# A macaron decoder step on one core: gate and up columns of both feed-forward layers in pairs, by seven half-size products

**Profiler page.** The page is one execution under the profiler, slowest core; times in us unless marked ns, Lnnn a source line. Parts: engine busy times, 40 slices in busy tenths (PEclk is TensorE's granted clock), DMA queues, the critical chain, the costliest instruction groups (busy, mean ns, idle before and its releaser), DMA issues.

```text
span 1422.4 us, 28663 instructions
## 1 busy us (share of the span) xinstructions
PE 1408.5 (99%) x11704; PEld 1383.5 (97%) x11704; DVE 780.1 (55%) x978; ACT 514.0 (36%) x779; POOL 172.3 (12%) x188
## 2 busy tenths in 40 slices
PE   8999999999999999999999999999999999999999
PEld 8999999999999999999998999999999999999999
DVE  4444444333347466576887899775554544443222
ACT  5322222222145445352143887643232222222111
POOL 1000000001100000007700110210245520000000
PEclk9999999999999999999999999999999999999999
DMA  6333333233423323228966675655368763323322
GB/s 180 90 88 90 94 96 89 83 109 105 120 76 102 89 59 89 71 77 297 310 210 211 197 187 152 195 167 167 89 176 208 212 157 88 88 87 94 96 85 82
DMA packets 271290, 187.29 MB, mean 132 GB/s; under 512 B 8081, under 2 KB 248177, under 8 KB 271105
## 3 DMA queue, kind: packets, MB, share of 16 engines
q1 hardware_dynamic: 258848, 151.56, 36.3%
q0 software_dynamic: 8928, 28.56, 7.7%
q10 hardware_dynamic: 3456, 6.39, 1.2%
HBM read 162.42 MB, written 17.77 MB: 127 GB/s over the span
## 4 chain that ended last, share of the span: by engine, by line
PE 85%; DVE 6%; ACT 3%; issue 2%; DMA 1%; SPq 1%; DVEq 0%; ACTq 0%; POOL 0%; POOLq 0%
PE ps L464 79%; PE ps L1992 2%; DVE w_lo L443 1%; DMA stage<-in_w_in 1%; DVE spl L1121 1%; PE ps L1768 1%; DMA gates_kept<-prod 1%; SPq L562 1%; PE ps L1797 1%; SPq L564 1%; PE ps L1962 1%; DVE spl_lo L1128 0%; DVE zd L1240 0%; ACT w_hi L438 0%; PE ps L1966 0%
## 5 line engine op out<-in xcount | busy, mean ns | idle before, releaser
L464 PE MATMUL ps<-xg_hi,w_hi 128*128 128x260 f32 x2512 | 512.1, 285 | 5.3 <-issue 3.9
L464 PE MATMUL ps<-xg_hi,w_lo 128*128 128x260 f32 x2512 | 506.6, 283 | 0.0
L464 PE MATMUL ps<-xg_lo,w_hi 128*128 128x260 f32 x2512 | 505.4, 283 | 0.0
L443 DVE TENSOR_TENSOR w_lo<-stage,w_hi 128x1024 fp32r<-128x1024 f32 (+1 forms) x229 | 296.6, 1295 | 250.9 <-ACT w_hi L438 246.0
L464 PEld LDWEIGHTS ps<-xg_hi,w_hi 128*128 128x128 f32 x2512 | 387.5, 189 | 13.7 <-issue 10.5
L464 PEld LDWEIGHTS ps<-xg_hi,w_lo 128*128 128x128 f32 x2512 | 387.6, 189 | 0.0
L464 PEld LDWEIGHTS ps<-xg_lo,w_hi 128*128 128x128 f32 x2512 | 387.0, 188 | 0.0
L438 ACT ACTIVATE w_hi<-stage 128x1024 fp32r<-128x1024 f32 (+1 forms) x229 | 237.2, 1037 | 308.3 <-PE ps L464 232.2
L464 PE MATMUL ps<-hid_hi,w_hi 128*128 128x260 f32 x704 | 141.9, 283 | 0.0
L464 PE MATMUL ps<-hid_hi,w_lo 128*128 128x260 f32 x704 | 141.5, 282 | 0.0
L464 PE MATMUL ps<-hid_lo,w_hi 128*128 128x260 f32 x704 | 141.3, 282 | 0.0
(11 more groups left out here) (312 smaller groups left out, 1433.5 us busy)
## 6 DMA issues: line engine op xcount, KB each, us to landing
stage<-in_w_in SPq DMA_DIRECT2D x69, 512.0 KB, 5.0
stage<-in_ffn_w_gate SPq DMA_DIRECT2D x44, 512.0 KB, 3.9
stage<-in_ffn_w_up SPq DMA_DIRECT2D x44, 512.0 KB, 3.9
stage<-in_ffn_w_down SPq DMA_DIRECT2D x32, 448.0 KB, 3.6
stage<-in_ffn_w_down SPq DMA_DIRECT2D x16, 512.0 KB, 3.9
pages<-in_cache_sb_k SPq DMA_DIRECT2D x32, 256.0 KB, 4.9
pages<-in_cache_sb_v SPq DMA_DIRECT2D x32, 256.0 KB, 3.8
gates<-gates_kept POOLq DMA_DIRECT2D x24, 260.0 KB, 4.0
```

The costliest lines, as they stand in the source:

```text
L443: nc.vector.tensor_tensor(low(u0)[:, 0:kt, :], stage[:, s, 0:kt, :], high(u0)[:, 0:kt, :].bitcast(F32), ALU.subtract).then_inc(unit_split, 1)
L464: mm = nc.tensor.matmul(out[:, h, :], wt[:, k, :], v[:, h * HALF:(h + 1) * HALF], start=start and k == 0 and n == 0, stop=stop and k == kt ...
```

**Starting point.**

- time, median of 3 runs: 1422.95 us (1422.73 to 1425.06)
- span of the profiled execution: 1422.4 us
- TensorE busy: 1408.5 us, 99%, 11704 matmuls
- VectorE busy: 780.1 us, 55%
- ScalarE busy: 514.0 us, 36%
- GpSimd busy: 172.3 us, 12%
- chain that ended last: TensorE 85%, VectorE 6%, ScalarE 3%

**Reference program.**

```python
def rmsnorm(x, g):
    xf = x.astype(jnp.float32)
    y = xf * lax.rsqrt(jnp.mean(xf * xf, axis=-1, keepdims=True) + EPS)
    return (y * g.astype(jnp.float32)).astype(x.dtype)

def swiglu(x, w_gate, w_up, w_down):          # w_gate, w_up: 1024 x 2816, w_down: 2816 x 1024
    return (jax.nn.silu(x @ w_gate) * (x @ w_up)) @ w_down

def block(x, lp, past):
    x = x + 0.5 * swiglu(rmsnorm(x, lp["ffn1_norm"]), lp["ffn1_w_gate"], lp["ffn1_w_up"], lp["ffn1_w_down"])
    m, new_state = mix_layer(rmsnorm(x, lp["mix_norm"]), lp, past)
    x = x + m
    x = x + 0.5 * swiglu(rmsnorm(x, lp["ffn2_norm"]), lp["ffn2_w_gate"], lp["ffn2_w_up"], lp["ffn2_w_down"])
    return x, new_state

# in ssd_recurrent, sampled tokens:
    h = h * da[..., None, None] + jnp.einsum("bgep,bgn->bgepn", xd, b_t)
```

**Change tried.** Of the 44 gate and up units of a layer, four stay as they were. The other 40 become 20 pairs of two column tiles each. A pair is a product of a 2 x 2 block matrix of weights (two column tiles, even and odd row tiles) with a 2 x 2 block matrix of normed activations (even and odd row tiles, two token halves), done by seven products of four row tiles and 260 tokens instead of eight. Each product has its own split weight block (128 x 512). GpSimd makes four sums of weight blocks for a pair. The activations are normed first (`xn`), seven operands are made and split at the start of the layer, and `x` is overwritten for a while and loaded again. A few products stay accumulated in one bank, and ScalarE keeps copies of partial results (`keep`, `rstd`). The loops over units are unrolled. The states of the sampled tokens, before behind the merge, now come after the last hidden row of feed-forward 2.

```diff
+PLAIN = 4
+PAIRS = FT - 2
+PRODUCTS = 7 * PAIRS
+SETS = 3
+QUART = DT // 2
+def place(pair, m):
+    late = 0 if pair == PAIRS - 1 else 2
+    return {1: max(7 * pair - 2, 0), 2: max(7 * pair - 1, 1), 6: 7 * pair + 2, 7: 7 * pair + 3, 5: 7 * pair + 4,
+            3: 7 * pair + 5 + late, 4: 7 * pair + 6 + late}[m]
...
 # ScalarE
+            def high_product(n, u_a, k):
...
+                if k < 4:
+                    act.wait_ge(unit_done, SPLITS + u_a + 2 + k // 2 + 1)
+                else:
+                    act.wait_ge(product_done.sem, product_done.at(PRODUCTS * (n - 1) + k - 3))
+                nc.scalar.activation(product_weights(u_a, k)[0], quarter(u_a, pair, m), ACT.Copy
+                                     ).then_inc(product_hi.sem, 1)
...
+                for k in range(PRODUCTS + 3):
...
+                    if m == 1:
+                        keep_p1(pair)
+                    elif m == 6:
+                        keep_p6(pair)
+                    elif m == 5:
+                        keep_p5(pair)
+                    if k + 3 < PRODUCTS:
+                        high_product(n, u_a, k + 3)
...
 # VectorE
+            def low_product(n, u_a, k):
+                hi, lo = product_weights(u_a, k)
+                dve.wait_ge(product_hi.sem, product_hi.at(PRODUCTS * (n - 1) + k + 1))
+                nc.vector.tensor_tensor(lo, quarter(u_a, *PRODUCT[k]), hi.bitcast(F32), ALU.subtract
+                                        ).then_inc(product_split.sem, 1)
+            def normed(n, c):
+                nc.vector.scalar_tensor_tensor(xn[:, c, :], x[:, c, :], norms[:, 2 * (n - 1), c:c + 1], rstd[:, :],
+                                               ALU.mult, ALU.mult).then_inc(xn_made.sem, 1)
...
+                    if j < 2:
+                        for c in range(QUART * j, QUART * j + QUART):
+                            normed(n, c)
+                    elif j == 2:
+                        low_operand(n, 1)
+                        low_operand(n, 2)
+                        low_product(n, u_a, 0)
+                        low_product(n, u_a, 1)
...
+                low_operand(n, 3)
+                low_operand(n, 5)
+                low_operand(n, 6)
+                low_product(n, u_a, 2)
+                low_operand(n, 7)
+                low_operand(n, 4)
+                for k in range(PRODUCTS + 4):
...
+                    if m == 2:
+                        take_c11(pair)
+                    elif m == 4:
+                        take_c21(pair)
+                    if m == 3 and pair % 2:
+                        times_c12(pair)
+                    if last_m == 5 and last_pair < PAIRS - 1:
+                        take_c22(last_pair)
+                    elif m == 5 and pair == PAIRS - 1:
+                        take_c22(pair)
+                    if k + 3 < PRODUCTS:
+                        low_product(n, u_a, k + 3)
+                    elif k == PRODUCTS - 2:
+                        rest_unit(u_b, 0, DOWN_K[0][1])
+                    if m == 2 and pair % 2:
+                        times_c11(pair)
+                    elif m == 4 and pair % 2:
+                        times_row2(pair)
+                    if old_pair % 2 and old_m in (3, 4):
+                        low_row(old_pair, old_m - 3)
...
 # GpSimd
+            def weight_sums(n, u_a):
...
+                make_s1_s3(0)
+                pool.wait_ge(xn_made.sem, xn_made.at((DT + 1) * n - 1))
+                nc.gpsimd.tensor_tensor(operand_made(5), b_part(0, 0), b_part(0, 1), ALU.subtract
+                                        ).then_inc(combs_made.sem, 1)
...
+                for pair in range(1, PAIRS):
+                    make_s1_s3(pair)
+                    make_s2(pair)
+                    make_s4(pair)
...
-            wait_output(pool, O_MERGE_A + DT - 1)
+            weight_sums(2, U_FFN2A)
+            pool.wait_ge(hid_ready, 2 * FT)
             load_late(0)
...
 # TensorE
-                with pe.Fori(0, FT // 2 - 1) as i:
-                    for j in range(4):
-                        multiply_unit(u_a + 4 + j, 4 * i, o_a + 4 + j, 4 * i, DT, xg)
+                def multiply_product(k):
...
+                    pe.wait_ge(product_split.sem, product_split.at(first + k + 1))
+                    if pair == 0:
+                        pe.wait_ge(operand_split.sem, operand_split.at((n - 1) * 7 + OPERANDS[m] + 1))
...
+                    elif m == 6:
+                        pe.wait_ge(p1_kept.sem, p1_kept.at(before + pair + 1))
+                    elif m == 5:
+                        pe.wait_ge(p6_kept.sem, p6_kept.at(before + pair + 1))
+                    elif m == 3:
+                        pe.wait_ge(p5_kept.sem, p5_kept.at(before + pair + 1))
+                    elif m == 4:
+                        pe.wait_ge(c22_taken.sem, c22_taken.at(before + pair + 1))
+                    opens = m in (1, 2, 7)
+                    for j in range(QUART):
+                        for i, (wt, v) in enumerate(((hi_w, hi), (hi_w, lo), (lo_w, hi))):
+                            mm = nc.tensor.matmul(out, wt[:, j, :], v[:, j, :], start=opens and j == 0 and i == 0,
+                                                  stop=j == QUART - 1 and i == 2, skip_group_check=not opens)
+                    mm.then_inc(product_done.sem, 1)
+                for k in range(PRODUCTS):
+                    multiply_product(k)
```

More of the change, by code:

```diff
@@ L90, with __init__, at @@
 SUMMED = 6
+PAIRS = FT - 2
+PRODUCTS = 7 * PAIRS
+SETS = 3
+QUART = DT // 2
+OPERANDS = {1: 0, 2: 1, 3: 2, 5: 3, 6: 4, 7: 5, 4: 6}
+def place(pair, m):
+    late = 0 if pair == PAIRS - 1 else 2
+    return {1: max(7 * pair - 2, 0), 2: max(7 * pair - 1, 1), 6: 7 * pair + 2, 7: 7 * pair + 3, 5: 7 * pair + 4,
+            3: 7 * pair + 5 + late, 4: 7 * pair + 6 + late}[m]
+PRODUCT = {place(pair, m): (pair, m) for pair in range(PAIRS) for m in range(1, 8)}
 class Signal:
     def __init__(self, sem, n):
-        self.sem, self.n = sem, n
+        self.sem, self.n, self.first = sem, n, 0
     def now(self, i, k=0):
-        return self.n * i + (self.n + k + 1)
+        return self.n * i + (self.first + self.n + k + 1)
     def before(self, i, k=0):
-        return self.n * i + (k + 1)
+        return self.n * i + (self.first + k + 1)
+class Again:
+    def __init__(self, signal, per):
+        signal.first = per
+        self.sem, self.n, self.per = signal.sem, signal.n, per
+    def at(self, count):
+        return self.n + count + (self.n * SB_T if count > self.per else 0)
 class Chain:
@@ L489, in xg, with xg0, loads_of, raw_half @@
             return xg_hi[:, k, :], xg_lo[:, k, :]
+        def xg0(k):
+            return xg0_hi[:, k, :], xg0_lo[:, k, :]
+        def loads_of(n, pair):
+            return (n - 1) * len(range(pair % SETS, PAIRS, SETS)) + pair // SETS + 1
+        def raw_half(u_a, pair, odd):
+            r = pair % SETS
+            if r == 2:
+                return raw_c[:, odd, :, :]
+            return stage[:, (u_a + 2 * r + odd) % STAGES, :, :].rearrange("p (j h) m -> p j (h m)", h=2)
+        def raw_third(pair):
+            return third_c[:, :, :] if pair % SETS == 2 else third[:, pair % SETS, :, :]
+        def quarter(u_a, pair, m):
+            if m == 7:
+                return raw_third(pair)
+            odd, second = {1: (0, 0), 6: (0, 0), 2: (1, 0), 3: (1, 0), 5: (0, 1), 4: (1, 1)}[m]
+            return raw_half(u_a, pair, odd)[:, :, P * second:P * second + P]
+        def product_weights(u_a, k):
+            r, at = (u_a + k % 4 // 2) % SPLITS, QUART * (k % 2)
+            return w_hi[:, r, at:at + QUART, :], w_lo[:, r, at:at + QUART, :]
+        def even_odd(v, odd, h):
+            return v[:, :, :].rearrange("p (j e) t -> p e j t", e=2)[:, odd, :, HALF * h:HALF * h + HALF]
+        def operand(m):
+            if m in (6, 7, 4):
+                n = (6, 7, 4).index(m)
+                return xt[:, n, 0, :, :], xt[:, n, 1, :, :]
+            odd, h = {1: (0, 0), 2: (1, 0), 3: (1, 1), 5: (0, 1)}[m]
+            return even_odd(xg_hi, odd, h), even_odd(xg_lo, odd, h)
+        def operand_made(m):
+            return {5: comb[:, 0, :, :], 6: comb[:, 1, :, :], 7: comb[:, 2, :, :], 4: comb[:, 3, :, :]}.get(m)
+        def b_part(odd, h):
+            return even_odd(xn, odd, h)
+        def operand_raw(m):
+            made = operand_made(m)
+            return made if made is not None else b_part(*{1: (0, 0), 2: (1, 0), 3: (1, 1)}[m])
+        def product_bank(pair, n):
+            return ((2, 3, 6), (4, 5, 7))[pair % 2][n]
+        def p6_keep(pair):
+            return rstd[:, HALF * (pair % 2):HALF * (pair % 2) + HALF]
+        def row_tile(pair, row):
+            return ((silu, sq), (prod, sumsq))[pair % 2][row]
         def wait_unit(dve, u0, step=0):
@@ L681, in inverse_rms @@
                 nc.scalar.activation(rstd[:, :], rstd[:, :], ACT.Exp, scale=-0.5).then_inc(rstd_ready, 1)
[L683 to L704, removed]
```

(110 more changed lines are left out.)

250 lines of the change are left out of this document (194 added, 56 removed).

**Effect.** The edit cost 0.71% of the run time.

The kernel with the change took 1433.43 us (median, 1432.14 to 1436.3); the kernel before took 1423.78 us beside it. The ratio is 1.0071, 95% interval [1.0058, 1.0083]: 0.7% slower, 9.7 us. The span of the profiled execution is 1432.0 us.

What follows compares the result with a forecast made beforehand. TensorE was taken to bound the kernel where the change acts. Saved matmuls less new waits, layer starts and down projection starts, 57 - 6 - 13 - 2 = 36 us, gave 1387 us, range 1368 to 1414.

Steps and rivals of the forecast that it cites:

- The saving: Gate and up pairs: 84 matmuls instead of 96, 480 fewer over twenty pairs in two layers, 57 us if TensorE stays fed.
- The middle of a layer: Pairs in both layers: VectorE beside GpSimd comes right at TensorE's pace; 0.15 us a pair of new waits, 6 us.
- VectorE's work alone: Per pair: splits, 260-wide sums, gating and splitting rows need 7.6 us of VectorE, against TensorE's 10.0 us.
- its work beside GpSimd: Per pair: with GpSimd at work half of the time, VectorE comes to 9.5 to 10.1 us.
- The start of a layer: Norming, chained sums and operand splits before the fourth product, covered by few plain units: TensorE idle 9 and 4 us.
- The strongest way to slower: If GpSimd slows every split, VectorE needs 12.5 us a pair; about 1477 us. Chance of any slower time 0.13.
- The states of the sampled tokens: Their 115 us from first load to last store should just hide behind the down projection's 126 us.

**Why the prediction was wrong.**

The forecast was 1387 us, 36 us faster; the kernel is 9.7 us slower. Two terms of the sum failed, both for VectorE. In the middle of the layers GpSimd's sums of weight blocks hold it up: 25 us lost where 6 were allowed. At their start it has more to do than TensorE can cover: 40 us lost where 13 were allowed. TensorE saves 57 us of matmuls and loses some 65 us, most of it waiting for VectorE.

**The saving was right.** 480 matmuls fewer at 0.1195 us each are 57 us.

**The middle of a layer: mechanism seen, size missed.** I allowed 0.15 us a pair, 6 us, for VectorE working beside GpSimd's weight sums. The middle runs at 392 matmuls in 50 us against 418 undisturbed: 0.65 us a pair. From 75 to 245 us and from 1110 to 1290 us the changed kernel issued 1317 and 1395 matmuls; at the undisturbed 8.34 a microsecond (1293 in 155 us, with the sums moved to VectorE) these take 158 and 167 us, so 25 us are lost. The term was four times too small. With GpSimd's sums cut to one column, and just as well with all four made by VectorE, the rate is back at 418 and the time falls by 28 us, to 1406 us. VectorE's work alone I had right (7.6 us a pair, 7.4 measured), and its work beside GpSimd nearly so: 9.5 to 10.1 us a pair forecast, 9.4 measured (44.0 of 50 us busy at 10.7 us a pair). The step that failed is setting this total against TensorE's 10.05 us a pair: that assumes that the loss spreads evenly. The timeline of the changed kernel shows otherwise; VectorE first, GpSimd below:

```profile
108.72 0.69 DVE L1317 TENSOR_TENSOR hid<-prod,hid 128x520 fp32r<-128x520 f32 x1
109.33 1.78 DVE L1255 TENSOR_TENSOR w_lo<-stage,w_hi 128x512 fp32r<-128x512 f32 x1
111.03 1.78 DVE L1317 TENSOR_TENSOR hid<-sumsq,hid 128x520 fp32r<-128x520 f32 x1
112.74 1.77 DVE L1255 TENSOR_TENSOR w_lo<-stage,w_hi 128x512 fp32r<-128x512 f32 x1
114.43 0.41 DVE L1286 TENSOR_TENSOR sq<-ps,keep 128x260 f32<-128x260 f32 x1
...
108.94 1.62 POOL L1925 TENSOR_TENSOR raw_c<-raw_c 128x512 f32<-128x512 f32 x1 [0.69 <-DVE w_lo L1255]
110.70 1.56 POOL L1913 TENSOR_TENSOR third<-stage 128x512 f32<-128x512 f32 x1
112.40 1.56 POOL L1914 TENSOR_TENSOR stage<-stage 128x512 f32<-128x512 f32 x1
```

While three of GpSimd's sums run one behind the other, three operations of 0.69 us in a row take 1.78 us each: they take turns. VectorE's operations start 1.70 us apart, about the 0.69 us that one takes alone and the 1.04 us that GpSimd's operation of this size takes where VectorE has little to do. In 5.1 us VectorE loses 3.3 us, more than its lead over TensorE: TensorE, which waits for the next operation in the queue (L1286, a sum of partial results), stops for up to 1.4 us, sixteen times in all. A mean of 88% busy hides this. The Trainium skill's page SBUF — State Buffer (Who interferes with whom) states that a VectorE instruction with two SBUF inputs contends with a GpSimd instruction that reads SBUF, and that one with at most one SBUF input, outside its 2-port modes, doesn't. The traces agree: the splits stretch from 0.69 to 1.78 us, sums with one input in PSUM stay at 0.415 us. With 88 extra sums by GpSimd on idle tiles the kernel that has the weight sums on VectorE rose from 1406 to 1467 us; with 176 fills in their place, which read nothing, it took 1404 us.

**The start of a layer: mechanism right, size a third of what it was.** At the start VectorE norms the activations and makes and splits seven operands, while TensorE has only the plain units, those left as they were, to work on. I put 13 us on this preparation (9 and 4 us in the two layers). In the windows from 27 to 75 us and from 1050 to 1108 us TensorE issued 183 and 156 matmuls fewer than the kernel before: 22 and 19 us, 40.5 together. With the preparation cut to one column of each block the kernel took 1405 us, 28 us less. What I had left out: VectorE does the preparation in one queue with the plain units' evacuations and the first weight splits, and GpSimd's three activation sums stretch it too. The operand splits of 128x1040 take 2.3 us beside such a sum and 1.2 us later:

```profile
41.63 4.62 DVE L1249 SCALAR_TENSOR_TENSOR xg_lo<-xn,xg_hi 128x1040 fp32r<-128x1040 f32 x2 [1.66 <-ACT xg_hi L838]
41.90 3.25 POOL L1932 TENSOR_TENSOR comb<-comb,xn 128x1040 f32<-128x1040 f32 x1
...
57.77 1.23 DVE L1249 SCALAR_TENSOR_TENSOR xg_lo<-comb,xg_hi 128x1040 fp32r<-128x1040 f32 x1
```

Moving these three sums to VectorE alone gained nothing (1436 us): VectorE then does them itself. With the weight sums on VectorE as well, moving the three sums and sorting the work by need gave 10 us for both starts (1396 us against 1406 us); an earlier copy of the first partial result gave nothing more (1397 us), nor did four more plain units (1398 us). VectorE's timeline has no gaps there, so I take its work to be longer than what TensorE has to do meanwhile; how the 40 us divide among the parts of that work was not measured further.

**The half clock cost little.** Behind the idle stretches the granted clock fell to 0.50, the 1.2 GHz level. With TensorE kept busy by extra matmuls the mean clock was 0.96 and 1.00 at the two starts, and the time stayed at 1434 us. That run alone does not settle it, because the extra matmuls ended late in the second layer. The timeline of the changed kernel says more:

```profile
62.98 0.68 DVE L1255 TENSOR_TENSOR w_lo<-third,w_hi 128x512 fp32r<-128x512 f32 x1
63.71 0.80 PE L2142 MATMUL ps<-xt,w_hi 128*128 128x260 f32 x2
...
1089.15 0.68 DVE L1255 TENSOR_TENSOR w_lo<-third,w_hi 128x512 fp32r<-128x512 f32 x1
1089.88 0.80 PE L2142 MATMUL ps<-xt,w_hi 128*128 128x260 f32 x2
```

The fourth product of each layer began as soon as VectorE had split its weights (63.66 and 1089.83 us), so the slow third product held nothing up. Some 17 slow matmuls behind it, 0.1 us longer each, are left in the two layers: under 2 us, an estimate from the timeline.

**The two costs are separate.** With the weight sums on VectorE and the preparation cut together the kernel takes 1375 us: both savings of 28 us in full, 9 us above the 1366 us that the saved matmuls alone would give. In all: -57 + 25 + 40 = +8 us against 9.7 measured; the last 2 us were not pursued.

**The strongest way to slower was the right one, priced wrongly.** I gave 1477 us for a slow-down of every VectorE split, and a chance of 0.13 to any slower time. Only the splits that meet a sum of GpSimd are slow; a part of the worst case together with a longer start was enough.

**The states of the sampled tokens**, moved behind the last hidden row of feed-forward 2, were rightly left out of the sum: they take 117 us there and their last store is issued 7 us before the last output.

**What to carry to other kernels.**

Work given to an idle GpSimd is not free if it reads SBUF while VectorE does two-operand work there: here four sums that VectorE makes in 1.8 us more a pair cost 28 us when GpSimd made them, and moving them turned a kernel 0.7% slower into one 1.3% faster. Compare not the means but the longest run of operations that meet, with the lead that the held-up engine has over the one that waits for it. When a scheme trades matmuls for preparation, price the whole queue of the preparing engine at each start, with what else stands in it; sorting the queue, with all sums in it, gave back 10 us of the 40 here.

**What the hardware showed unexpectedly.**

GpSimd pays too: its 128x512 operation of two inputs took 1.04 us in the median beside the down projection, where VectorE has little to do, 1.45 to 1.72 us in the means of the middle of the changed kernel's layers, and 1.94 us with VectorE busy 48.5 of 50 us. There 88 sums whose results no product needs cost the whole kernel 61 us, 0.69 us each, while 176 fills of 0.53 us left VectorE's split at 0.687 us and the time as it was.
